# Expert stages of a two-layer hybrid network on one core: an fp32 gather from x, direct logits, results summed in PSUM, nine weight places

### What is the reference?

```python
for l in range(DEPTH):                      # DEPTH = 2
    shift, scale, gate = adaln(c, ada_mix_w[l], ada_mix_b[l])
    h = x * (1 + scale) + shift
    y = ab_mixer(h, ...) if l % 2 == 0 else retention_mixer(h, ...)
    x = layer_norm(ALPHA * x + (1 + gate) * y, ln_mix_g[l], ln_mix_b[l])
    shift, scale, gate = adaln(c, ada_ffn_w[l], ada_ffn_b[l])
    h = x * (1 + scale) + shift
    y = hier_moe(h, ...)                    # 32 experts, 4 groups of 8, top 2, width 256
    x = layer_norm(ALPHA * x + (1 + gate) * y, ln_ffn_g[l], ln_ffn_b[l])
```

### Which lines change?

Seven things are changed together, in both layers unless said:

1. **Places.** Nine instead of seven. Place 7 is where the bf16 parts stood; place 8 is split over two regions, the second of them the gates of sublayer 0, so a load into it is two DMAs. Layer 0: chunk 6 waits for x of the mixer, chunks 7 and 8 for the eighth `third`. Layer 1: chunk 3 waits for the last turning of y, 4 to 7 for the mixer's last product, 8 for the twelfth `third`.
2. **Gather.** One fp32 product: the stationary operand is x itself, read with a step of 8 elements; 16 matmuls a quad instead of 48 bf16 ones. The splitting on ACT and DVE is gone.
3. **Logits.** hT is stationary, the router weights move, the bias is a one-row matmul; no turning back.
4. **Order at entry.** In layer 0 four `ada_sum` and both `third(6)`, `third(7)` move behind the last normalization, into the router; in layer 1 `third(11)` does. The test for overflow moves behind the selection. POOL scales x only after the last gather, with a gain that it multiplied by ALPHA before.
5. **Results.** DVE multiplies the down product by the gate (`gate_y`, instead of ACT's copy), all eight scatters of a quad's column accumulate in four PSUM banks (`Z`), and ALPHA times x is added there by four matmuls with the identity in the last quad, between its two down chunks. Statistics and normalization read PSUM. `accumulate`, `accumulate_last` and `residual_ahead` are gone.
6. **Retention.** The first chunk is a plain fp32 product from the raw weights; POOL splits nothing. Its weights are loaded after chunks 45 and 46 of the experts were used, before after 42 and 43.
7. The gate product of a quad starts when half of the gathered x is there.

```diff
+PLACES = 9
+SPLIT_PLACE = 8
 LAYER_CHUNKS = CHUNKS * QUADS
-PLACE_ORDER = ((3, 4, 0, 1, 2, 5, 6), (3, 4, 5, 0, 1, 2, 6))
+PLACE_ORDER = ((3, 4, 0, 1, 2, 5, 8, 6, 7), (3, 4, 5, 6, 0, 1, 2, 7, 8))
...
+                at = PLACE_ORDER[l][n % PLACES]
+                if at == SPLIT_PLACE:
+                    sp.dma_start(M[:, 5120:8192].rearrange("p (e n) -> p e n", e=3), src[0:3].rearrange("e p n -> p e n"))\
+                      .then_inc(ld, 16)
+                    sp.dma_start(dst[3], src[3]).then_inc(ld, 16)
+                    return
...
+            sp.wait_ge(x_ready, 2)
+            load_chunk(0, 6)
             sp.wait_ge(third_ps, LATE_M)
-            for n in range(6, LAYER_CHUNKS):
+            for n in range(7, LAYER_CHUNKS):
                 load_chunk(0, n)
...
+                elif n >= 5:
+                    sp.wait_ge(w_lo_ready, n - 4)
+                elif n == 4:
+                    sp.wait_ge(ret_ps, 2)
+                elif n == 3:
+                    sp.wait_ge(part_used, 1)
...
+            sp.wait_ge(chunk_used, LAYER_CHUNKS - 2)
             load_part(0)
...
+            sp.wait_ge(ryT_ps, RH)
+            load_chunk(1, 3)
             sp.wait_ge(y_ps, 8)
-            for n in (3, 4, 5):
-                load_chunk(1, n)
-            sp.wait_ge(x_ready, 6)
-            for n in range(6, LAYER_CHUNKS):
+            for n in range(4, LAYER_CHUNKS):
+                if n == SPLIT_PLACE:
+                    sp.wait_ge(third_ps, THIRDS)
                 load_chunk(1, n)
...
-                n = GROUPS + EXPERTS
                 for k in range(KD):
...
-                pe.wait_ge(logitT_sb, l + 1)
-                for t in range(TT):
-                    ins = pe.transpose(PS[:, 4, 64 * t:64 * t + n], logitT[:, P * t:P * (t + 1)], ident[0:n, 0:n])
+                    if k % 2 == 0:
+                        pe.wait_ge(hT_odd if k // 2 % 2 else hT_even, 2 * s + k // 4 + 1)
+                    for t in range(TT):
+                        pe.matmul(PS[:, LOGIT + t, 0:n], hT[:, k, P * t:P * (t + 1)], router_w[:, k, :], start=(k == 0), stop=False)
+                for t in range(TT):
+                    ins = pe.matmul(PS[:, LOGIT + t, 0:n], ones[0:1, :], router_b[0:1, :], start=False, stop=True)
...
+                    third(6, 6)
+                    pe.wait_ge(third_ready, 7)
+                    third(7, 6)
+                else:
+                    third(11, 6)
                 pe.wait_ge(mask_ready, l + 1)
...
-                pe.matmul(PS[:, 5, 32:64], ones, mask[:, 0, :], start=True, stop=False)
-                pe.matmul(PS[:, 5, 32:64], upper, mask[:, 1, :], start=False, stop=True)
-                pe.matmul(PS[:, 5, 64:96], ones, mask[:, 0, :], start=True, stop=False)
...
-                            for j in range(3):
-                                ins = pe.matmul(o, x_parts[j][:, t, k, :], sel[b][:, t].rearrange("p e s -> p (e s)"),
-                                                start=(t + j == 0), stop=(t + j == TT + 1))
...
+                if q % QUADS >= 2:
+                    pe.wait_ge(y_ready, 2 * (q - 1))
+                for k in range(KD):
+                    o = PS[:, GATH[k // 4], P * (k % 4):P * (k % 4) + P]
+                    for t in range(TT):
+                        ins = pe.matmul(o, xk[:, t, k, :], sel[b][:, t].rearrange("p e s -> p (e s)"), start=(t == 0), stop=(t == TT - 1))
+                    if k % 4 == 3:
+                        ins.then_inc(gath_ps, 1)
...
+                last = q % QUADS == QUADS - 1
                 pe.wait_ge(y_ready, 2 * q + h + 1)
...
-                    c = 2 * h + t
-                    if 4 * q + c >= 2:
-                        pe.wait_ge(acc_done, 4 * q + c - 1)
-                    pe.matmul(PS[:, SCAT[t], :], turn[b][:, 2 * P + P * t:2 * P + P * (t + 1)], y_sb[:, HALF * h:HALF * (h + 1)],
-                              start=True, stop=True).then_inc(scat_ps, 1)
+                    ins = pe.matmul(PS[:, Z[2 * h + t], :], turn[b][:, 2 * P + P * t:2 * P + P * (t + 1)],
+                                    y_sb[:, HALF * h:HALF * (h + 1)], start=(q % QUADS == 0), stop=last)
+                    if last:
+                        ins.then_inc(scat_ps, 1)
...
+                        if u == 0:
+                            pe.wait_ge(gath_sb, 2 * q + half + 1)
...
+                if i + 1 < QUADS:
+                    pe.wait_ge(gath_sb, 2 * (q + 2))
...
+                    if i == QUADS - 1 and k == 0:
+                        for c in range(4):
+                            h, t = c // 2, c % 2
+                            pe.wait_ge(x_full, 4 * l + t + 1)
+                            pe.matmul(PS[:, Z[c], :], ident, x[:, t, HALF * h:HALF * (h + 1)], start=False, stop=False)
...
+            for part in range(2):
+                raw, ld, loaded = part_raw(part)
+                raw = raw.rearrange("p (k n) -> p k n", k=4)
+                pe.wait_ge(ld, loaded)
+                pe.wait_ge(hT_even, 5 + part)
+                pe.wait_ge(hT_odd, 5 + part)
+                for t in range(TT):
+                    for k in range(4):
+                        kk = 4 * part + k
+                        ins = pe.matmul(PS[:, t, :], hT[:, kk, P * t:P * (t + 1)], raw[:, k, :], start=(kk == 0), stop=(kk == KD - 1))
+                    if part:
+                        ins.then_inc(ret_ps, 1)
+                if part == 0:
+                    ins.then_inc(part_used, 1)
...
+                    ins = dve.tensor_scalar(x[:, t, :], x[:, t, :], mv[:, t, 0:1], rstd[:, t:t + 1], ALU.subtract, ALU.mult)
+                elif s < SUBLAYERS - 1:
+                    dve.wait_ge(rstd_made, 2 * s + t + 1)
...
+                    ins = dve.tensor_tensor(sel[b][:, t], slot_no, rk, ALU.is_equal)
+                ins.then_inc(sel_ready, 1)
...
+            def gate_y(l, q):
+                for h in range(2):
+                    if h:
+                        dve.wait_ge(chunk_used, CHUNKS * (q + 1))
                     else:
-                        dve.tensor_tensor(cut, cut, PS[:, SCAT[t], :], ALU.add).then_inc(acc_done, 1)
-
...
+                    dve.tensor_tensor(y_sb[:, cut], PS[:, DOWN[h], :], gates[:, 2 * l + 1, cut], ALU.mult).then_inc(y_ready, 1)
...
-                if i:
-                    accumulate(l, q - 1, i == 1)
                 if i + 2 < QUADS:
                     select(l, i + 2, b)
+                    weight(l, i + 2, b)
+                gate_y(l, q)
...
-            for n in range(7 * KD + 4, LATE):
-                ada_sum(n)
             residual(0, 1)
...
             h_banks(1)
-            for m, bank in ((6, 6), (7, 7)):
-                third(m, bank)
+            for n in range(7 * KD + 4, LATE):
+                ada_sum(n)
...
+                    pool.wait_ge(weighted, QUADS * (s // 2) + 2)
+                    ch.step(pool.tensor_scalar(ln_g[:, :], ln_g[:, :], ALPHA, None, ALU.mult))
+                    ch.step(pool.tensor_scalar(ln_b[:, :], ln_b[:, :], ALPHA, None, ALU.mult))
+                    pool.wait_ge(gath_ps, 2 * QUADS * (s // 2 + 1))
+                    ch.hold()
+                else:
+                    pool.wait_ge(xT_ps, 4 * (s + 2))
```

300 lines of the change are left out of this document (128 added, 172 removed).

### What did one profiled run look like?

One profiled execution on the slowest core, in us unless ns is written; L12 is line 12 of the kernel. 1 busy time (PEld: TensorE's weight loads), 2 busy tenths in 40 slices (PEclk: granted clock), 3 DMA queues, 4 the chain that ended last, 5 costly groups with the idle time before them and its releaser, 6 DMA issues.

```text
span 982.3 us, 12274 instructions
## 1 busy us (share of the span) xinstructions
PE 743.9 (76%) x5176; PEld 477.9 (49%) x5176; DVE 450.2 (46%) x732; ACT 233.8 (24%) x415; POOL 139.0 (14%) x69
## 2 busy tenths in 40 slices
PE   3599999938777667763897999989928776677763
PEld 2377684625333323321776788868616333233320
DVE  5748666880222012117586875885681220122116
ACT  0024240223111101103323334554033111011101
POOL 0000130060000000017477500000060000000003
PEclk9999799869989888987897999999768887789877
DMA  9979476977999999996484686756525999999992
GB/s 336 363 284 328 152 261 245 381 284 292 408 409 409 409 409 409 409 406 215 160 315 171 232 315 221 282 224 265 223 119 229 409 409 408 410 408 409 409 408 99
DMA packets 93794, 307.74 MB, mean 313 GB/s; under 512 B 10629, under 2 KB 11686, under 8 KB 93610
## 3 DMA queue, kind: packets, MB, share of 16 engines
q1 hardware_dynamic: 91424, 306.84, 81.4%
q10 hardware_dynamic: 2314, 0.10, 0.1%
HBM read 305.87 MB, written 1.05 MB: 312 GB/s over the span
## 4 chain that ended last, share of the span: by engine, by line
PE 44%; DMA 38%; DVE 9%; ACT 3%; POOL 2%; SPq 2%; issue 2%; DVEq 0%; ACTq 0%; POOLq 0%
DMA W<-in_moe_w_up 23%; DMA M<-in_moe_w_up 5%; DMA W<-in_moe_w_gate 5%; PE PS L981 5%; PE PS L1233 4%; PE PS L1234 4%; PE PS L1235 4%; PE PS L1067 4%; PE PS L1170 3%; PE PS L894 3%; DMA W<-in_moe_w_down 2%; DMA M<-in_ada_mix_w 2%; PE PS L947 2%; SPq L494 2%; PE PS L1289 2%
## 5 line engine op out<-in xcount | busy, mean ns | idle before, releaser
L981 PE MATMUL PS<-W,M 128*32 128x256 f32 x1792 | 141.1, 473 | 106.9 <-DMA W<-in_moe_w_gate 53.3
L1536 DVE TENSOR_TENSOR M<-M,PS 128x256 f32<-128x256 f32 x16 | 9.7, 607 | 327.9 <-ACT M L696 327.9
L981 PEld LDWEIGHTS PS<-W,M 128*32 128x32 f32 x1792 | 66.6, 133 | 183.7 <-issue 65.9
L1233 PE MATMUL PS<-w_hi,h_hi 128*128 128x512 f32 x192 | 79.0, 411 | 6.6 <-DVE h_lo L1743 3.7
L1310 DVE TENSOR_TENSOR w_lo<-W,w_hi 128x2048 fp32r<-128x2048 f32 x25 | 63.1, 2524 | 41.8 <-ACT w_hi L813 41.8
L1234 PE MATMUL PS<-w_lo,h_hi 128*128 128x512 f32 x192 | 77.8, 405 | 0.0
L1235 PE MATMUL PS<-w_hi,h_lo 128*128 128x512 f32 x192 | 77.3, 403 | 0.0
L813 ACT ACTIVATE w_hi<-W 128x2048 fp32r<-128x2048 f32 x27 | 51.6, 1915 | 94.5 <-PE PS L1235 94.0
L1881 POOL TENSOR_TENSOR M<-M,gates 128x512 f32<-128x512 f32 x8 | 10.6, 1328 | 441.9 <-DVE M L1515 441.9
L1348 DVE SCALAR_TENSOR_TENSOR M<-M,c_silu 128x1024 f32<-128x1024 f32 x49 | 62.9, 1283 | 14.9 <-DMA M<-in_ada_mix_w 10.7
L696 ACT ACTIVATE M<-PS 128x256 f32<-128x256 f32 x16 | 6.1, 384 | 266.9 <-PE PS L981 266.9
(11 more groups left out here) (270 smaller groups left out, 1112.5 us busy)
## 6 DMA issues: line engine op xcount, KB each, us to landing
W<-in_moe_w_gate SPq DMA_DIRECT2D x28, 2048.0 KB, 23.9
...
```

Of the source, the lines that this page charges most:

```text
L981: ins = pe.matmul(PS[SLOTS * e:SLOTS * (e + 1), GU, FE * u:FE * (u + 1)], xselT[:, k, SLOTS * e:SLOTS * (e + 1)], w[:, e, FE * kk:FE * (kk ...
L1233: pe.matmul(PS[:, n % 4, :], h_hi[:, tok], hi[:, k, :], start=(kk == 0), stop=False)
```

### What were the times without the change?

| | us |
|---|---|
| median of three runs | 983.26 (981.71 to 983.58) |
| the profiled execution | 984.04 |
| its span in the profile | 982.3 |
| busy: PE / DVE / ACT / POOL | 743.9 / 450.2 / 233.8 / 139.0 |
| mean DMA rate, 307.7 MB in all | 313 GB/s |

### What did the forecast say?

Expert stages last as long as their DMA transfers; DMA's idle entries and work after the last chunk can be won. 21.8 + 1.5 + 30.3 = 53.6 us gives span 928.7, or 929.6 from the median; range 920 to 944.

### What happened to the run time?

New time over old: 0.9469, so faster.

| | before | after |
|---|---|---|
| median of the runs, us | 982.88 (981.71 to 983.58) | 931.86 (925.64 to 932.82) |
| profiled execution, us | 984.04 | 931.04 |
| its span, us | 982.3 | 929.3 |

The changed kernel takes 0.9469 of the time, 95% interval 0.9426 to 0.9512. I had predicted 929.6 from the median and a span of 928.7. The total is met within 0.6 us of span, in part by luck: the stages are not met so well, and most of what follows is about that.

What follows compares the result with a forecast made beforehand.

Steps and rivals of the forecast that it cites:

- DMA never idles: Layer 0's expert entry: nine chunks keep DMA busy until 223.9, first used at 211 to 213; last chunks 14.15 us earlier.
- Rival 3: Chunks 7 and 8 come no sooner, SyncE blocked in its queue; 2 x 5.13 us lost per idle layer: 940; chance 0.08.
- Layer 0's exit: End of layer 0's experts: chunk 45 at 417.5, down product done at 433.2, x at 441.6, 21.8 us earlier.
- Retention: After layer 0's experts: first two chunks done 29.8 us behind x, before 31.3; 1.5 us won, bounds 4.5 and -9.
- Layer 1's entry: Layer 1's router: gather at 719, before 736.90; DMA idles less, two more chunks in; stream ends 27.1 us earlier.
- Layer 1's exit: End of layer 1's experts: chunk 45 at 923.9, down product done at 938.0, end at 948.9 instead of 979.2.
- Low clock in the exits (1): Half clock doubles scatter, down and identity in both exits, 14 us each if all is hit: 944 to 958; chance 0.12.
- TensorE as the bound (2): Low clock through every quad: TensorE needs 37.6 us against the stream's 30.8, DMA stops: 1080; chance 0.05.
- the better case (4): Retention's first chunk and third(11) in full clock, the gather nearer 3.5 us: 921 to 924; chance 0.13.

Runs made afterwards that it cites:

- second pair: Traces of one more execution of each kernel, nothing altered; the changed kernel measured 933.33 us, 0.9549 of before, and the kernel before against itself 1.001.

### Why was the prediction right, and where it was not?

**The bound and layer 0's entry.** "DMA never idles": right. Mixer to chunk 45 won 13.8 us of the 14.15, and the run with the sums put back shows the slack. Inside that, one time was off without harm. Counted from the mixer's last product (181.2 in my sum, 174.55 in after), I had VectorE's sums end at 13.0 us and the logits at 9.4, so the chain would wait for the sums. The sums do end at 12.6, but the logits at 14.5, and the chain waits for these; the gather comes at 24.7 us (forecast 20.9).

**The places.** Rival 3 priced them at 10.3 us; the run with seven says 12 to 15, 4.0 of it in layer 0, where seven would no longer do.

**Layer 0's exit.** Predicted 24.1 us from chunk 45 to x (the terms I listed add up to 24.5), measured 25.0 and 24.8; the identity products stood on the path at 3.6 us, as priced. That they could go into a wait of TensorE 10 us earlier I did not see.

**Retention.** Predicted 1.5 us (by the listed terms 1.2), measured 2.9 and 2.1. GpSimd's rotation starts here (after, then before):

```profile
466.04 1.63 POOL L1347 TENSOR_TENSOR W<-M,trig_r 128x512 f32<-128x512 f32 x1 [14.49 <-ACT M L849]
```
```profile
497.09 2.92 POOL L1318 TENSOR_TENSOR W<-M,trig_r 128x512 f32<-128x512 f32 x1 [19.59 <-ACT M L850]
```

That is 30.0 us behind x, forecast 29.8, and 33.7 before, where I had reckoned from the end of the second chunk at 31.3. ScalarE's wait stayed, 14.04 against 14.48, as forecast.

**Layer 1's entry is the step that failed:** "hT at 707.7, logits at 710.4". That is 2.7 us; they took 8.1 (7.01 and 1.06), and 5.0 in the execution at full clock. I priced 16 matmuls on 36 columns by what they stream, and not as 32 passes with a stationary load of 128 columns each: 0.13 us at full clock and 0.22 at half. Behind it third(11) took 8.0 us, beyond my upper bound of 7.6, and the gather 7.9 in place of 7.2. The gather came 20.5 us behind x (forecast 14.7), DMA lost 11.9 us there (forecast 5 to 7), and the stream's end moved by 21.6 us (27.1; bounds 24 to 30). In the second pair of traces, where the changed kernel's logits ran mostly at full clock, the gather came 17.4 us behind x and the end moved by 24.7. My bounds were too narrow, since they took the gates product alone as unknown.

**Layer 1's exit.** Predicted 3.2 us, measured 1.2. 1.5 of it is chunk 45's product, which I took at 1.93 as before; in after it ran 3.42, behind a wait of 3.3 us.

**Rivals.** Low clock in the exits (1): the scatter and identity rows ran in full clock, but the mechanism was real at the other end, in both routers (windows below). TensorE as the bound (2): no, though its share is 83%; 83% of 30.8 us is 25.7 us of work a quad, where I had 22.4; of the difference the gather is 0.7 (7.9 for 7.2). The places (3) and the better case (4): no.

```profile
181.00:200.00 19.00, 18.74 (x82) 18.39 (x82) 12.88 (x55) 2.83 (x6) 0.00 (x0) 0.50 1.03 409
676.00:694.00 18.00, 18.00 (x55) 11.63 (x53) 6.04 (x40) 3.08 (x7) 0.00 (x0) 0.50 0.80 307
```

**The sum.** 53.6 forecast, 53.0 measured. Behind the mixer it is 46.3 (52.6 in the second pair), and the two misses, 6.8 us too little in the mixer and 7.4 too much in the rest, cancelled: luck, not a sum that came out. A forecast of one execution against another carries a term of some 7 us of this kind, and my working had none. The range of 920 to 944 had room for both.
